# Reordering the start-up of a fused encoder block: three small loads, two weight splits and the partial sums of the modulation

## What was changed

Three small loads (`sink_r`, `table`, `relb`) go from SyncE's queue to ScalarE's, and their two matmuls ahead of the turns of the second half of x. ScalarE splits the second half of weight stage 0 ahead of stage 1, and VectorE follows; two quarter steps, the split of stage 1 and six of the scale steps come later. On TensorE the three groups of column sums each stand later. Of the second half of the shift one step instead of three stands ahead of `wlo(2)`, and `wlo(3)` goes to the beginning of the FFN's loop. The load of stage 2 waits for the first `w_hi` instead of the second.

```diff
@@ -444,10 +444,6 @@
                 sp.dma_start(x_nat[:, 2 * half:2 * half + 2, :],
                              x[0].rearrange("(t p) d -> p t d", p=P)[:, 2 * half:2 * half + 2, :]
                              ).then_inc(x_loaded[half], 16)
-            sp.dma_start(sink_r[:], attn_sink).then_inc(bias_consts, 16)
-            sp.dma_start(table[:], table_c.ap()).then_inc(bias_consts, 16)
-            sp.wait_ge(pool_set, 5)
-            sp.dma_start(relb[0:NB, :], rel_bias).then_inc(bias_consts, 16)
             load_w(0, slice(0, 4), first_ready[6])
             load_w(0, slice(4, DT), raw_ready[0])
             load_scale(1, 0)
@@ -456,7 +452,7 @@
             load_scale_half(0)
             load_scale_half(1)
 
-            sp.wait_ge(whi_done, 2)
+            sp.wait_ge(whi_done, 1)
             load_w(2, everything, raw_ready[0])
 
             sp.wait_ge(s_mm, 1)
@@ -668,6 +664,9 @@
                 a.dma_start(rows[r0:r0 + src.shape[0], :], src).then_inc(rows_loaded, 16)
             for half in range(2):
                 a.dma_start(rows[R_QKG:R_QKG + 2, half * DH:(half + 1) * DH], qk_norm_g[0]).then_inc(rows_loaded, 16)
+            a.dma_start(sink_r[:], attn_sink).then_inc(bias_consts, 16)
+            a.dma_start(table[:], table_c.ap()).then_inc(bias_consts, 16)
+            a.dma_start(relb[0:NB, :], rel_bias).then_inc(bias_consts, 16)
             a.wait_ge(c_step, 1)
             sc.activation(cact[:], bank[2][:, 0:DT], ACT.Silu).then_inc(c_step, 1)
             sc.activation(warm[:, 2:3], eps_t[:], ACT.Sqrt)
@@ -710,16 +709,16 @@
             sc.activation(w_hi[0][:, 0:4 * 2 * P], w_first[0][:, 0:4 * 2 * P], ACT.Copy).then_inc(first_split, 1)
             first_hi(0)
             first_hi(1)
-            whi(1)
+            a.wait_ge(raw_ready[0], 16)
+            sc.activation(w_hi[0][:, 4 * 2 * P:], w_first[0][:, 4 * 2 * P:], ACT.Copy).then_inc(whi_done, 1)
             first_t(0)
             first_t(1)
             a.wait_ge(bias_mm, 1)
             sc.activation(row8[:], bank[3][0:QH, :], ACT.Copy).then_inc(rowpad_done, 1)
-            evac_x(1)
+            whi(1)
             first_hi(2)
             first_hi(3)
-            a.wait_ge(raw_ready[0], 16)
-            sc.activation(w_hi[0][:, 4 * 2 * P:], w_first[0][:, 4 * 2 * P:], ACT.Copy).then_inc(whi_done, 1)
+            evac_x(1)
             a.wait_ge(rowpad_done, 1)
             a.dma_start(bias_rows.rearrange("(h j) -> h j", h=QH), row8[:]).then_inc(rows_stored, 16)
             evac_x(2)
@@ -1235,46 +1234,44 @@
             split_first(slice(0, 4 * 2 * P))
             first_lo(0)
             first_lo(1)
-            for k in range(4, DT):
-                quarter_step(1, k)
+            v.wait_ge(whi_done, 1)
+            split_first(slice(4 * 2 * P, 2048))
+            quarter_step(1, 4)
+            quarter_step(1, 5)
 
             v.wait_ge(s_mm, 2)
             ve.tensor_tensor(modv[:, DT + 2:DT + 4], modv[:, DT + 2:DT + 4], bank[7][:, 2:4], ALU.add).then_inc(lb_dve, 1)
-            v.wait_ge(whi_done, 1)
-            ve.tensor_tensor(w_lo[1][:], w_first[1][:], as_f32(w_hi[1][:]), ALU.subtract).then_inc(wlo_done, 1)
+            quarter_step(1, 6)
+            quarter_step(1, 7)
             v.wait_ge(lb_dve, 2)
             v.wait_ge(s_mm, 3)
             first_factor((2, 3), (bank[7][:, 4:5], bank[7][:, 5:6]))
-            scale_step(0)
             first_lo(2)
             first_lo(3)
-            for k in range(1, DT):
+            scale_step(0)
+            scale_step(1)
+            wlo(1)
+            for k in range(2, DT):
                 scale_step(k)
-            v.wait_ge(whi_done, 2)
-            split_first(slice(4 * 2 * P, 2048))
             v.wait_ge(s_mm, 4)
             first_factor(range(4, DT), [bank[7][:, d + 2:d + 3] for d in range(4, DT)])
-            shift_step(0, 0)
             first_lo(4)
             first_lo(5)
-            shift_step(0, 1)
-            shift_step(0, 2)
+            for k in range(3):
+                shift_step(0, k)
             first_lo(6)
             first_lo(7)
             for k in range(3, DT):
                 shift_step(0, k)
-            for k in range(3):
-                shift_step(1, k)
+            shift_step(1, 0)
             shift_finish(0)
             wlo(2)
-            for k in range(3, DT):
+            for k in range(1, DT):
                 shift_step(1, k)
             shifted_lo(0)
-            shifted_lo(1)
             shift_finish(1)
-            for d in range(2, DT):
+            for d in range(1, DT):
                 shifted_lo(d)
-            wlo(3)
             ve.tensor_tensor(dh(0), l0[:, 0], l0[:, 1], ALU.max).then_inc(lb_dve, 1)
             v.wait_ge(lb_dve, 3)
             ve.tensor_tensor(dh(1), l0[:, 0], dh(0), ALU.subtract).then_inc(lb_dve, 1)
@@ -1328,6 +1325,7 @@
                                      ).then_inc(f.alo, 1)
 
                 if with_ada:
+                    wlo(f.n0 + 3)
                     shift_product(0)
                     pair(1, 2, 0, early=lambda f: shift_product(1))
                     v.wait_ge(wb_sum, 1)
@@ -1807,14 +1805,14 @@
             turn(bank[1], x_nat, 0, (0, 1))
             pe.wait_ge(c_step, 2)
             turn(bank[2], x_nat, 1, (0, 1))
-            pe.wait_ge(x_loaded[1], 16)
-            turn(bank[1], x_nat, 0, (2, 3)).then_inc(x_tr, 1)
-            turn(bank[2], x_nat, 1, (2, 3)).then_inc(x_tr, 1)
 
             pe.wait_ge(bias_consts, 48)
             pe.wait_ge(vec_step, 2)
             te.matmul(bank[3][0:QH, :], relb[:], table[:], start=True, stop=True).then_inc(bias_mm, 1)
             te.matmul(bank[0][:, 0:QH], ones[0:1, :], sink_r[:], start=True, stop=True).then_inc(sink_step, 1)
+            pe.wait_ge(x_loaded[1], 16)
+            turn(bank[1], x_nat, 0, (2, 3)).then_inc(x_tr, 1)
+            turn(bank[2], x_nat, 1, (2, 3)).then_inc(x_tr, 1)
             pe.wait_ge(norms[0].rt, 2)
             for rows_done, part in ((1, (0, 1)), (2, (2,)), (3, (3,))):
                 pe.wait_ge(xn_done, rows_done)
@@ -1857,33 +1855,33 @@
             half_quarter()
             pe.wait_ge(first_split, 2)
             lo_hi(0, (0, 1))
-            pe.wait_ge(lb_dve, 2)
-            column_sums(12, quarter_acc[1], 4, 2)
             hi_lo(0, (0, 1))
             pe.wait_ge(norms[0].t, 1)
             turn_xn(3)
+            pe.wait_ge(lb_dve, 2)
+            column_sums(12, quarter_acc[1], 4, 2)
             pe.wait_ge(norms[0].t, 2)
             turn_x(2)
+            pe.wait_ge(wlo_done, 1)
             hi_hi(0, (2, 3))
             lo_hi(0, (2, 3))
             hi_lo(0, (2, 3))
             pe.wait_ge(xT_act, 2)
             pe.wait_ge(rowpad_done, 1)
-            pe.wait_ge(whi_done, 1)
+            pe.wait_ge(whi_done, 2)
             hi_hi(1, range(4))
             hi_lo(1, range(4))
-            column_sums(20, scale_acc, 6)
             pe.wait_ge(xT_act, 3)
             turn_xn(4)
             pe.wait_ge(norms[0].t, 4)
             turn_x(3)
             turn_x(4)
-            pe.wait_ge(wlo_done, 1)
+            pe.wait_ge(wlo_done, 2)
             lo_hi(1, range(4)).then_inc(first_used, 1)
             pe.wait_ge(xT_act, 5)
             turn_xn(5)
             turn_xn(6)
-            pe.wait_ge(wlo_done, 2)
+            column_sums(20, scale_acc, 6)
             for tiles in ((4, 5), (6, 7)):
                 if tiles[0] == 6:
                     pe.wait_ge(norms[0].t, 5)
@@ -1897,8 +1895,8 @@
             turn_x(5)
             turn_x(6)
             lo_hi(1, (4, 5))
+            hi_lo(1, (4, 5))
             column_sums(28, ada_acc, 10)
-            hi_lo(1, (4, 5))
             pe.wait_ge(norms[0].t, 8)
             turn_x(7)
             hi_hi(1, (6, 7))
```

## What the kernel has to compute

```python
c_act = jax.nn.silu(c)
mods = jnp.split(c_act @ w_ada[l] + b_ada[l], N_MOD, axis=-1)
sh1, sc1, g1, sh2, sc2, g2, sh3, sc3, g3 = mods
h = modulate(rmsnorm(x, norm_g[l, 0]), sh1, sc1)          # h * (1 + scale) + shift
x = x + 0.5 * g1[:, None, :] * swiglu(h, w_ffn1_in[l], w_ffn1_out[l])
h = modulate(rmsnorm(x, norm_g[l, 1]), sh2, sc2)
...                                                       # HGRN2 and windowed attention, x + gate2 * mixed
x = x + 0.5 * g3[:, None, :] * swiglu(h, w_ffn2_in[l], w_ffn2_out[l])
```

## Where the time went without the edit

| | |
|---|---|
| median of 3 executions | 1080.27 us (1077.49 to 1081.55) |
| the profiled execution: its own time, its span | 1080.27 us, 1078.3 us |
| busy, share of the span | TensorE 98%, weight loads 81%, VectorE 53%, ScalarE 36%, GpSimd 4% |
| granted clock of TensorE, mean | 0.999 |
| TensorE's longest waits from 0 to 110 us | 5.3 us for `rows`, 3.1 us for `ident`, 1.4 us for `x_nat`, 0.7 us for `h_hi`, 0.7 us for `quarter_acc` |
| split of a weight stage: `w_hi` on ScalarE, `w_lo` on VectorE, mean of 81 | 1.916 us, 2.306 us |

### Profiler output for the unedited kernel

One profiled execution on the slowest core, in us unless ns is written; L12 is line 12 of the kernel. 1 busy time (PEld: TensorE's weight loads), 2 busy tenths in 40 slices (PEclk: granted clock), 3 DMA queues, 4 the chain that ended last, 5 costly groups with the idle time before them and its releaser, 6 DMA issues. The chain is left out here.

```text
span 1078.3 us, 12558 instructions
## 1 busy us (share of the span) xinstructions
PE 1058.2 (98%) x5054; PEld 872.8 (81%) x5054; DVE 567.2 (53%) x643; ACT 388.7 (36%) x429; POOL 41.9 (4%) x31
## 2 busy tenths in 40 slices
PE   5999999999999999999999999999999999999998
PEld 4888888888888888888787788888888888888887
DVE  5795545454645579467675558874323232232323
ACT  5554242332323264353423664452212121323231
POOL 0000000000000060010000000330000000000000
PEclk9999999999999999999999999999999999999999
DMA  9657645545445423422123001223232323232312
GB/s 318 235 196 273 211 178 192 197 174 216 157 172 217 161 78 97 100 79 78 40 79 98 1 2 40 78 79 117 78 117 78 117 78 117 78 117 78 108 48 78
DMA packets 93738, 133.50 MB, mean 124 GB/s; under 512 B 10721, under 2 KB 77149, under 8 KB 93574
## 3 DMA queue, kind: packets, MB, share of 16 engines
q1 hardware_dynamic: 93374, 130.83, 36.2%
q10 hardware_dynamic: 328, 2.17, 0.5%
HBM read 130.88 MB, written 4.21 MB: 125 GB/s over the span
## 5 line engine op out<-in xcount | busy, mean ns | idle before, releaser
L1688 PE MATMUL bank<-h_hi,w_hi 128*128 128x512 f32 x880 | 345.5, 393 | 0.2 <-DVE w_lo L1065 0.2
L1065 DVE TENSOR_TENSOR w_lo<-w_raw,w_hi 128x2048 fp32r<-128x2048 f32 x81 | 186.8, 2306 | 300.5 <-ACT w_hi L656 300.5
L1690 PE MATMUL bank<-h_hi,w_lo 128*128 128x512 f32 x880 | 342.6, 389 | 0.0
L1689 PE MATMUL bank<-h_lo,w_hi 128*128 128x512 f32 x880 | 342.5, 389 | 0.0
L656 ACT ACTIVATE w_hi<-w_raw 128x2048 fp32r<-128x2048 f32 x81 | 155.2, 1916 | 502.7 <-PE bank L1690 497.6
L1688 PEld LDWEIGHTS bank<-h_hi,w_hi 128*128 128x128 f32 x880 | 165.2, 188 | 36.3 <-issue 2.2
L1690 PEld LDWEIGHTS bank<-h_hi,w_lo 128*128 128x128 f32 x880 | 165.2, 188 | 34.6
L1689 PEld LDWEIGHTS bank<-h_lo,w_hi 128*128 128x128 f32 x880 | 165.3, 188 | 33.9 <-issue 0.5
L1688 PE MATMUL bank<-a_hi,w_hi 128*128 128x512 f32 x352 | 137.5, 391 | 0.0
L1690 PE MATMUL bank<-a_hi,w_lo 128*128 128x512 f32 x352 | 137.0, 389 | 0.0
L1689 PE MATMUL bank<-a_lo,w_hi 128*128 128x512 f32 x352 | 137.0, 389 | 0.0
(11 more groups left out here) (255 smaller groups left out, 948.6 us busy)
## 6 DMA issues: line engine op xcount, KB each, us to landing
w_raw<-in_w_ffn_in SPq DMA_DIRECT2D x42, 1024.0 KB, 5.1
ada<-in_w_ada SPq DMA_DIRECT2D x28, 1024.0 KB, 5.0
w_raw<-in_w_ffn_out SPq DMA_DIRECT2D x22, 1024.0 KB, 4.9
w_raw<-in_w_mix_in SPq DMA_DIRECT2D x11, 1024.0 KB, 5.2
shift_in<-in_w_ada SPq DMA_DIRECT2D x4, 1024.0 KB, 9.2
scale_in<-in_w_ada SPq DMA_DIRECT2D x4, 512.0 KB, 7.2
x_nat<-in_x SPq DMA_DIRECT2D x2, 1024.0 KB, 8.9
scale_half<-in_w_ada SPq DMA_DIRECT2D x2, 1024.0 KB, 11.4
```

The costliest lines, as they stand in the source:

```text
L1065: ve.tensor_tensor(w_lo[n % 2][:], src[:], as_f32(w_hi[n % 2][:]), ALU.subtract).then_inc(wlo_done, 1)
L1688: te.matmul(out_ap, wh, xh, start=first, stop=False)
L1689: te.matmul(out_ap, wh, xl, start=False, stop=False)
L1690: return te.matmul(out_ap, wl, xh, start=False, stop=last)
```

## A guess before measuring

TensorE's back-to-back rows were taken to bound the kernel, passing early gains or losses to the end one for one. Terms -0.4 + 0.8 + 1.7 + 1.9 = +4.0 us, less a little, gave 1083.5 us, range 1078.5 to 1088.5.

## Timing with the edit

Change in run time: +0.53%.

| | before | changed |
|---|---|---|
| median of 7 executions each | 1078.08 us (1077.49 to 1081.55) | 1083.43 us (1081.32 to 1089.96) |
| ratio | | 1.0053, 95% interval 1.0027 to 1.0079 |
| ratio, measured again (23 and 12 executions) | | 1.0023, 95% interval 1.0006 to 1.0039 |
| profiled execution: its own time, its span | 1080.27 us, 1078.3 us | 1089.03 us, 1086.5 us |
| mean granted clock of the profiled execution | 0.999 | 0.991 |

So the changed kernel is slower, by 0.2 to 0.5%. Executions of one and the same kernel lie up to 9 us apart, and the longer ones are mostly those with the lower mean granted clock: of the kernel before, 18 executions beside the experiments with a mean granted clock of 0.997 or more took 1079.2 us on average, and 39 with a lower one 1082.8 us. Of the changed kernel, 9 took 1082.6 us and 11 took 1086.6 us. At either level the change costs 3.5 to 3.8 us.

A forecast was written before the change was run, and what follows sets the result against it.

The forecast's parts named there:

- taken off without a price: From the sum of +4.0 us, a little was subtracted that the weight split ahead of its use may hide.
- The shift: Last column sums on TensorE: a wait of about 1.1 us, and 0.8 us more in the h_lo tiles behind it.
- The scale sums: Before h_hi on TensorE: 1.05 us sums, 0.6 us factors, 0.7 us h_hi uncovered; +1.7 us, old 0.46 us wait gone.
- The first sums: First column sums on TensorE: 1.24 us to the finished h_hi tile, only one 0.5 us turn covering it; +0.8 us.
- The bias matmuls in the wait for x: At the start, bias matmuls move into the wait for the second half of x: -0.4 us.
- The earlier loads of the shift: On VectorE: they free it only where it then waits for the factors; no term in the sum.
- Slow matmuls that stay slow through the new waits: TensorE's start: some 16 more matmuls at +0.26 us, near 1088 us; clearly slower end, chance of slower 0.28.
- An earlier end: TensorE's start: the slow 0.51 us matmuls end earlier, the way to a faster kernel; chance of faster 0.10.

## Looking back

### Why the prediction was right on the time, and which of its steps missed

The prediction put the changed kernel at 1083.5 us, slightly slower than the 1080.27 us it knew, because three groups of column sums had been moved right ahead of the work that needs them. The kernel took 1083.43 us; seven executions of before had a median of 1078.08 us, so the difference, 5.4 us, was larger than the 3.2 us forecast. Measured again, the medians lay 1.7 us apart (the ratio 1.0006 to 1.0039 with 95% confidence). That forecast and time agree to 0.1 us is luck: the terms add up to +4.0 us, of which 0.8 us was taken off without a price, the terms erred both ways, and the median of before moved by 2 us with four more executions.

**The main cause** is what the prediction named: TensorE, which waited for next to nothing in this stretch (its matmuls from 30 us to the loop show one wait, 0.31 us, where the prediction counted 1.7 us), waits for chains of engines that nothing covers any more: 0.88 us for the chain behind the first column sums, 1.47 us for the one behind the scale sums, 1.04 us ahead of the last shift sums. The first matmul of the FFN's loop came at 68.45 us before and at 74.13 us in a profile of the changed kernel in which the first matmuls were slow for as long. What the beginning loses goes into the end: with the reordering but without the moved loads the loop began at 71.73 us and 1010.0 us remained behind it, against 68.45 us and 1009.9 us before, in the two profiles with the granted clock at 1.00 all the way from there. With the loads moved alone the kernel took 0.9992 of the time of before (0.9972 to 1.0011), and no part of the change but the reordering has the waits.

**The shift, forecast +1.9 us: right in its mechanism, too small: 3.4 us.** One step instead of three stands ahead of a 2.28 us weight split, so seven steps (5.54 us) stand behind it; TensorE waits 1.04 us ahead of the last sums, and eight `h_lo` matmuls take 3.40 us instead of 2.29 us as they wait for one tile after the other. These are the two terms of the forecast, some 2.1 us together. What was left out is what came next: the granted clock fell to 0.50 there, and the following eight matmuls took 2.89 us to the next group instead of 1.83 us. Together 3.2 us of the 3.4 us on the way from tile 4 to the loop; over the four profiles with this order of the shift the part from the eight matmuls ahead of the last sums to the loop takes 2.7 to 3.5 us more than before, by where the low clock fell. With this group alone put back the kernel took 1.0002 of the time of before (0.9984 to 1.0019), and the wait and the low clock at 62 to 66 us were gone. This is the dearest part of the change. The 1.2 us of the scale sums should still be in that kernel; the interval is too wide to show them.

**The scale sums, forecast +1.7 us: 1.2 to 1.3 us.** The wait of 1.47 us ahead of tile 4 was there in every kernel with the new order of the scale sums, as the durations of the rows had it: 0.6 us of factors and 0.7 us of `h_hi`, with handovers. The 0.2 us that the forecast added for the next tile were nothing new: the pair of tiles 4 and 5 took 1.16 us before and takes 1.14 us now. And the old wait of 0.46 us, which went, stood on the weight load; the matmuls began 2.01 us after the group ahead of them, which takes 1.81 us, so they had lost 0.2 us by it. With the scale group put back the stretch from tile 2 to tile 4 fell from 13.0 to 12.2 us, but that kernel's median was no lower (1086.26 us, 9 of 12 executions with a mean granted clock under 0.997).

**The first sums, forecast +0.8 us: 1.08 us or a gain, by the clock.** With the first matmuls at 0.51 us each up to 28 us and more, the new order costs 1.08 us. With matmuls at 0.30 us the old order is no better: with the loads moved alone TensorE waited 1.55 us there, because on VectorE the split of stage 1 stood ahead of the factor, and from tile 0 to tile 2 it took 8.06 us; with the new order it waits 0.88 us and takes 7.5 to 7.7 us. Counted from the first `w_lo` matmul on, from where these kernels run equally fast, it is 5.13 us against 4.25 us: a gain of 0.9 us. The prediction had read the order of the engines from one execution at one clock.

**The bias matmuls in the wait for x, forecast -0.4 us: right, though the first matmul shows nothing of it.** It came at 19.91 us instead of 19.93 us, because the second half of x came 0.35 us later in this execution (work on it began at 13.63 us instead of 13.28 us). From there to the first transposes of the normalized rows it took 3.01 to 3.02 us in all five profiles with the loads moved, and 3.39 us in all three without: 0.38 us gained. When x came differed by 0.9 us between the profiles.

**The earlier loads of the shift** made VectorE wait for nothing less, as forecast: its wait of 3.01 us for that load became 2.20 us for the scale sums.

**Slow matmuls that stay slow through the new waits**, the way that the prediction saw to 1088 us, didn't come: in the changed kernel they ended at 29 us at the latest, as before. An earlier end, its way to a faster kernel, came in one of its two profiles, at about 20 us; but it came in one of two of the kernel before as well (loop at 66.43 us) and with the reordering alone, so it is no effect of the change. The Trainium skill, "TensorE: Matmul & The Clock Gate", section "Part 1: The HAM clock gate (the “warmup” mystery)", says that "the default state is throttled, and activity releases the throttle", and that the number of slow matmuls at the start varies from run to run; the traces agree, with 0.51 us a matmul until 28.8 us in one execution of before and until some 21 us in another.

**How much is left to chance.** The changed kernel's first profile also held 13.7 us of low clock from 593 us on. Such a stretch doesn't need the change: the second profile of before has 3.4 us of it at 588 us, the one with the loads alone 10.2 us. Ahead of it TensorE waits 1.5 to 2.2 us for the attention's first logits, in the two profiles without such a stretch too. In the four profiles with a part of the reordering that have it, it lasts 13.7 to 17.1 us; whether the reordering makes it longer isn't shown. On average over all executions the granted clock is the same, 0.995 for both kernels. Split by the mean granted clock the difference is 3.5 us at 0.997 and more (9 executions against 18) and 3.8 us below (11 against 39). That the first seven executions of before are so fast, and the difference therefore 5.4 us, fits with chance in the clock; only one of the seven has its clock on record (0.999), so it isn't shown. An estimate from the terms above gives 2.6 to 3.4 us where the matmuls are fast early and stay so (-0.4, -0.9, +1.2 and +2.7 to +3.5 us) and 5.3 us where they are slow until 28 us (-0.4, +1.1, +1.2 and +3.4 us). The averages over all executions lie 3.2 us apart. The slow matmuls ended early in six of the eight profiles; for the other executions it isn't on record, so the share of each case isn't shown.

### What to carry to other kernels

A small result that another engine turns into a factor belongs as far ahead of its consumer as the chain behind it is long: here 0.95 us of sums, 0.6 us of factors and 0.7 us of activation need 1.5 us of other work on TensorE in between. Moving a producer behind a weight split or some matmuls of another tile looks free on its own engine and costs the whole chain on the bounding one. And where a start can run at two clocks, lay out the order against both: an order that suits matmuls of 0.51 us may not suit those of 0.25 us.

### What the runs showed of the hardware

- A wait of about 1 us can be followed by a loss of the same size. In the four profiles with the new order of the shift (1.03 to 1.04 us of wait, then eight one-column matmuls and `h_lo` matmuls with waits of 0.3 us) the granted clock fell to 0.50 at 1.0 to 3.2 us after it; in the four with the old order it stayed at 1.00 there, also when the old order was put back into the changed kernel. Eight matmuls in the low stretch took 2.89 us instead of 1.83 us. It doesn't follow each time: behind the wait of 1.47 us ahead of tile 4 the clock fell in two of four profiles. And the runs don't part the wait from the thin work behind it. Stretches of the changed kernel's second profile:

```profile
20.00:28.00 8.00, 8.00 (x27) 7.03 (x28) 4.20 (x8) 4.67 (x6) 0.00 (x0) 1.00 1.07 375
...
62.00:70.00 8.00, 6.63 (x24) 4.53 (x23) 7.45 (x16) 4.01 (x7) 0.00 (x0) 0.79 0.50 173
```

- The first of these rows shows that a granted clock of 1.00 isn't to be trusted at the start: TensorE was busy for the whole stretch, and groups of four matmuls took 2.05 us, where such groups take 1.07 us later. The Trainium skill, "TensorE: Matmul & The Clock Gate", section "Seeing it yourself", warns that the events of the clock gate in a trace have been seen to be unreliable; the durations agree with the warning. At the start, go by the durations of equal matmuls.
